# Four of five threshold counts of a top-k search as summed signs on ScalarE

### What does this kernel compute?

```python
logits = jax.nn.relu(jnp.einsum('bqhd,bld->bqhl', qi, ki))
index = jnp.einsum('bqhl,bqh->bql', logits, wi).astype(jnp.float32)
index = jnp.where(admissible[None], index, -jnp.inf)
top_val, sel = lax.top_k(index, topk)
...
s = jnp.einsum('bqkgd,bqnkd->bqkgn', qg, kg).astype(jnp.float32) * (hd ** -0.5)
p = jax.nn.softmax(s, axis=-1).astype(v.dtype)
o = jnp.einsum('bqkgn,bqnkd->bqkgd', p, vg)
```

### What does the change do?

A count becomes a ScalarE pass `Sign(above - index)` with an accumulated sum; the number of keys above the threshold is then (n - sum) / 2. The first four counts of each search are made so, the fifth stays on VectorE. ScalarE makes count i right behind its copies of head i's turned probabilities. VectorE waits for the sum in `search`, makes the small steps and signals the next threshold through the semaphore `aimed`; the steps stand one head later than before, and `keep` and `complete` move likewise.

```diff
+AFTER_TURN = {**{i: ("search", i, 0) for i in range(COUNTS)}, COUNTS: ("keep", 0, 0), COUNTS + 1: ("complete", 0, 0)}
+def reduce_order(t):
+    order, held, ends = [], held_heads(t), (len(groups_of(t)) - 1, len(chunks_of(t)) - 1)
+    for kind, h, c in attention_order(t):
+        order.append((kind, h, c))
+        if searching(t) and (kind, h, c) == ("score", 0, ends[1]):
+            order.append(("begin", 0, 0))
+        if searching(t) and h in (AFTER_TURN if kind == "turn" and c == ends[0] and h + held >= heads_of(t) else ()):
+            order.append(AFTER_TURN[h])
+        if searching(t) and kind == "score" and c == ends[1] and h - held in AFTER_TURN:
+            order.append(AFTER_TURN[h - held])
+    return order
+def counted_order(t):
+    order = []
+    for kind, h, g in copy_order(t):
+        order.append((kind, h, g))
+        if searching(t) and kind == "turn" and g == len(groups_of(t)) - 1 and h < COUNTS - 1:
+            order.append(("count", h, 0))
+    return order
...
+            def count_signs(t, i):
+                n, no = keys_of(t), len([x for x in range(t) if searched(x)])
+                if i == 0:
+                    act.wait_ge(guessed, no + 1)
+                act.wait_ge(aimed, aimed_no(t, i))
+                act.activation(work[:, 0:n], idx_of(t)[:, 0:n], ACT.Sign, bias=above, scale=-1.0, accum_out=signs)\
+                   .then_inc(signs_summed, 1)
...
             def search(t, i):
...
-                if i == 0:
-                    dve.wait_ge(guessed, no + 1)
-                    if t != SAMPLE:
-                        step(dve.memset(idx[0:CHUNK, n - CHUNK:n], MASKED))
                 now, was = counted(t, i)
-                step(dve.tensor_scalar(work[:, 0:n], idx_of(t)[:, 0:n], above, None, ALU.is_gt, ALU.add, accum_out=seen))
-                step(dve.tensor_scalar(now, seen, -AIM, None, ALU.add))
+                if i < COUNTS - 1:
+                    dve.wait_ge(signs_summed, (COUNTS - 1) * no + i + 1)
+                    step(dve.tensor_scalar(now, signs, -0.5, n / 2 - AIM, ALU.mult, ALU.add))
+                else:
+                    step(dve.tensor_scalar(work[:, 0:n], idx_of(t)[:, 0:n], above, None, ALU.is_gt, ALU.add,
+                                           accum_out=seen))
+                    step(dve.tensor_scalar(now, seen, -AIM, None, ALU.add))
...
-                step(dve.scalar_tensor_tensor(out=above, in0=move, scalar=far, in1=above,
-                                              op0=ALU.mult, op1=ALU.add))
+                dve.scalar_tensor_tensor(out=above, in0=move, scalar=far, in1=above, op0=ALU.mult, op1=ALU.add)\
+                   .then_inc(aimed, 1)
+                dve.wait_ge(aimed, aimed_no(t, i + 1))
...
-                    if c == len(chunks_of(t)) - 1 and t != SAMPLE and searched(t + 1):
-                        first = held_heads(t) - 1
-                        if first <= h < first + COUNTS:
-                            search(t + 1, h - first)
-                        if h == first + COUNTS:
-                            keep(t + 1)
-                        if h == AH - 1:
-                            complete(t + 1, 0)
```

More of the change, by code:

```diff
@@ L149, in attention_order, with searching @@
     return order + [("value", *last)]
+def searching(t):
+    return t != SAMPLE and searched(t + 1)
+AFTER_TURN = {**{i: ("search", i, 0) for i in range(COUNTS)}, COUNTS: ("keep", 0, 0), COUNTS + 1: ("complete", 0, 0)}
[17 more added lines that the diff above has]
+    return order
 def copy_order(t):
@@ L358, in hybrid_stream_step @@
         drop8 = sb("drop8", [P, 8])
-        found = sb("found", [P, 17])
+        found = sb("found", [P, 18])
         (total, squares, mean, var, dev, above, slope, flattest, steepest, seen, over, over_was, far, move, gap,
-         any_far, left) = (found[:, i:i + 1] for i in range(17))
+         any_far, left, signs) = (found[:, i:i + 1] for i in range(18))
         bias = sb("bias", [P, NK], BF16)
@@ L448, in hybrid_stream_step @@
         guessed = sem("guessed")
+        aimed = sem("aimed")
+        signs_summed = sem("signs_summed")
         far_ready = sem("far_ready")
@@ L616, in wait_value, with aimed_no @@
                     wait_filled(eng, value_no[no])
+        def aimed_no(t, i):
+            return COUNTS * len([x for x in range(t) if searched(x)]) + i + (t != SAMPLE)
         def last_index(t):
@@ L1316, in attend @@
             def attend(t):
-                for kind, h, g in copy_order(t):
+                for kind, h, g in counted_order(t):
                     if kind == "between":
                         between(h, g)
+                    elif kind == "count":
+                        count_signs(t + 1, h)
                     elif kind == "exp":
@@ L1617, in add_index, with begin_search @@
                 wait_drained(dve, last_index(t))
+            def begin_search(t):
+                n, no = keys_of(t), len([x for x in range(t) if searched(x)])
+                if t != SAMPLE:
+                    dve.wait_ge(index_summed, 2 * (no + 1))
+                    dve.memset(idx[0:CHUNK, n - CHUNK:n], MASKED).then_inc(aimed, 1)
+                    dve.wait_ge(aimed, aimed_no(t, 0))
             def counted(t, i):
@@ L1765, in attend @@
                     dve.wait_ge(ao_stored, 16 * t)
-                for kind, h, c in attention_order(t):
+                for kind, h, c in reduce_order(t):
                     if kind == "between":
                         between(h, c)
+                    if kind == "begin":
+                        begin_search(t + 1)
+                    if kind == "search":
+                        search(t + 1, h)
+                    if kind == "keep":
+                        keep(t + 1)
+                    if kind == "complete":
+                        complete(t + 1, 0)
                     if kind != "score":
```

### What did one profiled run look like?

One profiled execution on the slowest core, in us unless ns is written; L12 is line 12 of the kernel. 1 busy time (PEld: TensorE's weight loads), 2 busy tenths in 40 slices (PEclk: granted clock), 3 DMA queues, 4 the chain that ended last, 5 costly groups with the idle time before them and its releaser, 6 DMA issues.

```text
span 829.7 us, 12299 instructions
## 1 busy us (share of the span) xinstructions
PE 766.2 (92%) x4167; PEld 641.8 (77%) x4167; DVE 484.5 (58%) x1188; ACT 337.0 (41%) x759; POOL 168.0 (20%) x361
## 2 busy tenths in 40 slices
PE   6899989899999898997999999999999999999993
PEld 5688868787878788877788887888788688888882
DVE  6543687979797897889756332323465533332244
ACT  6555565757575665667462111111245210101110
POOL 1332314131302113020203211222240111100111
PEclk9998999999999999999999999999999999999997
DMA  9620030303022010031446112222576632333431
GB/s 295 210 85 23 25 116 16 115 10 103 19 77 79 9 65 29 26 83 46 136 163 156 64 66 70 70 70 70 162 230 194 181 95 90 106 101 126 126 102 38
DMA packets 36863, 79.80 MB, mean 96 GB/s; under 512 B 13712, under 2 KB 14880, under 8 KB 35536
## 3 DMA queue, kind: packets, MB, share of 16 engines
q1 hardware_dynamic: 29968, 59.81, 23.1%
q0 software_dynamic: 6416, 19.31, 7.4%
q10 hardware_dynamic: 432, 0.09, 0.1%
HBM read 58.67 MB, written 20.53 MB: 95 GB/s over the span
## 4 chain that ended last, share of the span: by engine, by line
PE 56%; DVE 22%; DMA 6%; ACT 6%; issue 6%; POOL 2%; DVEq 0%; SPq 0%; ACTq 0%; POOLq 0%
PE bank L909 40%; DVE probs L1781 3%; PE bank L928 3%; DVE work L1632 3%; DMA xT<-turned_x 3%; DVE w_lo L1526 2%; PE bank L1086 2%; PE bank L941 2%; PE bank L1075 2%; DMA turned_x<-xT 1%; DMA stage<-in_w_out 1%; PE bank L1011 1%; DVE idx L1613 1%; DVE work L1667 1%; DVE top L1665 1%
## 5 line engine op out<-in xcount | busy, mean ns | idle before, releaser
L909 PE MATMUL bank<-w_hi,xT 128*128 128x512 f32 (+1 forms) x1040 | 335.9, 392 | 6.8 <-DVE xT L1559 4.0
L909 PEld LDWEIGHTS bank<-w_hi,xT 128*128 128x128 f32 x1040 | 194.6, 190 | 50.7 <-DMA xT<-turned_x 4.8
L909 PE MATMUL bank<-w_lo,xT 128*128 128x512 f32 (+1 forms) x520 | 200.5, 386 | 0.0
L909 PEld LDWEIGHTS bank<-w_lo,xT 128*128 128x128 f32 x520 | 99.0, 190 | 17.2
L1086 PE MATMUL bank<-v_sb,pT 128*128 128x64 f32 x648 | 87.9, 272 | 6.5 <-ACT pT L1334 6.3
L1086 PEld LDWEIGHTS bank<-v_sb,pT 128*128 128x128 f32 x648 | 81.8, 193 | 11.3 <-ACT pT L1334 10.6
L909 PE MATMUL bank<-w_hi,mT 128*128 128x512 f32 x256 | 82.9, 397 | 1.6 <-DVE w_lo L1526 1.6
L1334 ACT COPY pT<-bank 128x384 f32<-128x384 f32 (+3 forms) x108 | 50.7, 476 | 74.2 <-PE bank L1075 72.7
L1075 PE MATMUL bank<-ident,probs 128*128 128x128 f32 (+1 forms) x284 | 47.6, 280 | 17.9 <-ACT probs L1323 17.6
L909 PEld LDWEIGHTS bank<-w_hi,mT 128*128 128x128 f32 x256 | 48.1, 188 | 14.4 <-DVE w_lo L1526 3.2
L1323 ACT ACTIVATE probs<-probs,low 128x128 f32<-128x128 f32 (+7 forms) x60 | 47.9, 799 | 27.0 <-DVE low L1781 27.0
(11 more groups left out here) (231 smaller groups left out, 1246.1 us busy)
## 6 DMA issues: line engine op xcount, KB each, us to landing
xT<-turned_x SPq DMA_DIRECT2D x34, 512.0 KB, 4.0
stage<-in_w_in SPq DMA_DIRECT2D x40, 256.0 KB, 2.8
turned_x<-xT SPq DMA_DIRECT2D x9, 1024.0 KB, 5.2
xin<-in_x_prompt SPq DMA_DIRECT2D x16, 256.0 KB, 3.9
y_row<-in_x_prompt SPq DMA_DIRECT2D x16, 256.0 KB, 5.3
stage<-in_w_out SPq DMA_DIRECT2D x16, 256.0 KB, 3.0
out<-y_row POOLq DMA_DIRECT2D x16, 256.0 KB, 2.4
early<-in_w_in SPq DMA_DIRECT2D x3, 1024.0 KB, 6.8
```

Of the source, the lines that this page charges most:

```text
L909: mm = pe.matmul(out, (lo if which == 2 else hi)[:, k, :], (w_lo if which == 1 else w_hi)[slot][:, k, 0:width], start=(i == 0), stop=(i == ...
```

### How long did it take before?

| | |
|---|---|
| time, median of 3 runs | 830.8 us (829.52 to 831.72) |
| profiled execution, its span | 829.7 us |
| TensorE matmul busy | 766.2 us (92%) |
| VectorE busy | 484.5 us (58%) |
| ScalarE busy | 337.0 us (41%) |
| GpSimd busy | 168.0 us (20%) |
| TensorE busy from 90 to 400 us | 281.52 of 310 us |
| VectorE busy from 90 to 400 us | 259.98 of 310 us |
| ScalarE busy from 90 to 400 us | 196.02 of 310 us |

### What was expected?

TensorE was taken as the bound: 2 us won in the last searching tile, 14 us of new waits in six earlier tiles replacing most of 13 us, 3 us staying; about 1 us longer in sum, so 832 us, range 824 to 838 us.

### Faster or slower?

The kernel now needs 3.8% more time.

| | before | after |
|---|---|---|
| time, median | 831.26 us (829.52 to 833.68) | 864.09 us (862.04 to 864.66) |
| profiled execution, its span | 829.7 us | 863.1 us |
| TensorE matmul busy, 4,167 matmuls each | 766.2 us | 780.7 us |
| VectorE busy | 484.5 us | 458.1 us |
| ScalarE busy | 337.0 us | 363.3 us |

The kernel became slower: the ratio is 1.0385, with a 95% interval of 1.0365 to 1.0405. VectorE was relieved by 26 us and ScalarE was given 26 us. Of the 33.4 us between the two profiled spans, 14.5 us are longer busy time of TensorE for the same matmuls, and 18.9 us are more idle time (82.4 against 63.5 us, span less busy time). Nearly all of it lies in the attention tiles: from the first scaling of attended rows to the last, the kernel before took 359.6 us and the kernel after 390.9 us.

The account below looks back on a forecast made before the run.

Parts of the forecast that it names:

- TensorE sets the end: From 90 to 400 us TensorE is busy for all but some 28 us, so its waits decide the time.
- the fourth count during each of the first six searches: ScalarE, six tiles before the last searching one: the fourth count delays the next exponential, some 2.3 us a tile, 14 us.
- the four counts of the last search: Last searching tile: each ScalarE count holds up TensorE by about 1.25 us, 5 to 5.5 us together.
- 2 us were to be won there: Last searching tile: 5 to 5.5 us of waiting for counts replaces 7.2 us of present waits.
- The 7.2 us that the forecast set against the counts: TensorE's present waits that the prediction assigned to the last searching tile.
- of the old waits for exponentials and copies only 3 us would stay: Six earlier tiles: new waiting replaces most other TensorE waits, 13 us or so, of which perhaps 3 us stay.
- the forecast's terms: TensorE waits: 2 us won in the last searching tile, 14 us new before it, 3 of 13 us staying.
- The sum: Whole kernel: the gains and losses in TensorE's waits together make it about 1 us longer.
- the way to a slower end: ScalarE's threshold waits also delay later copies and the last search steps: 1 us more a tile, about 838 us.
- 28 counts would take over 30 us off VectorE: VectorE loses 28 counts of about 1.1 us each at 896 keys, over 30 us in all.

### Why was the prediction wrong?

The forecast was 832 us, about as before, with a range up to 838 us; the changed kernel took 864.1 us. The main cause of the loss is where two kinds of step were put in the engines' fixed orders, not what they cost: the counts, the fourth of each search above all, stood on ScalarE ahead of exponentials that TensorE awaited, and the dropping of surplus keys stood on VectorE behind the subtraction of the turned index queries, for whose input VectorE stood idle (3.77 us at the end of the four-block tile). With the counts moved behind the exponentials and the dropping back ahead of that step, and all four counts still on ScalarE, the kernel took 826.8 us, 0.9956 times the kernel before.

- That TensorE sets the end, and that its waits price the change: right as far as it went, as it left out the speed of the matmuls behind a wait. Of the 33.4 us between the profiled spans, 18.9 us are more idle time of TensorE.
- That the fourth count during each of the first six searches would hold up TensorE by some 2.3 us, 14 us in all, because its threshold had to wait for a reduction and the small steps: right in mechanism and in sum. The six waits measured 3.14, 3.04, 2.94, 2.37, 2.04 and 1.28 us, 14.8 us together. With the counts behind the exponentials none of the waits for exponentials was over 1.0 us.
- That the four counts of the last search would cost 5 to 5.5 us: right, 5.1 us (1.59, 1.17, 1.18 and 1.17 us). But 2 us were to be won there, and none was: all waits for exponentials of that tile came to 6.5 us, against 6.2 us before. The 7.2 us that the forecast set against the counts began in the tile ahead and held every wait, not only those by a count.
- That of the old waits for exponentials and copies only 3 us would stay: mis-sized. All such waits came to 29.8 us; less the 14.8 and 5.1 us of the counts, 9.9 us stayed. With that the sum of these waits rose by 7.2 us, from 22.6 us, and not by 1 us (by 2 us, if the forecast's terms are added as they stand).
- The sum put the later dropping at nothing, without a reason. Late search steps stood in the forecast only as the way to a slower end, through ScalarE's waits, at 1 us a tile and 838 us. But the dropping was late by its own place: TensorE's wait for the scaled attended rows rose from 0.5 to 9.9 us, and 2.3 us more fell on a subtraction behind the scaling. With the dropping alone moved ahead of the subtraction again the first wait was back at 0.5 us, the second was gone, and the kernel took 850.0 us, 14 us less. With the new order alone, and every count on VectorE, it took 845.5 us against 830.0 us before: 15.5 us for the order of VectorE's steps.
- The step that failed most: the sum counted waits at their length and took TensorE's speed as given. The same 4,167 matmuls took 14.5 us longer, while the granted clock stood at 0.50 in the attention tiles for some 38 us against some 3 us, in stretches that followed single waits of 1.34 to 3.14 us. The mean clock was 0.967 against 0.985. This is the largest part of the loss, larger than the 7.2 us of waits for exponentials and copies or the 9.4 and 2.3 us behind the late dropping.
- That 28 counts would take over 30 us off VectorE: it was 26 us, as the count was priced at 896 keys for every search. The relief could buy only what was waited for: the kernel with both moves was 0.4% faster than the one before, and how much of that the relief gave was not tried apart. That ScalarE was given too much is ruled out: in the kernel with both moves it had 360.3 us to do, nearly the same as the 363.3 us of the slow one.

How the loss divides between a wait and the clock behind it was read from busy times; no kernel kept TensorE busy through a wait to try it. Nor does the low clock go wait by wait: with the dropping alone put back the waits for the scaled rows fell from 9.9 to 0.5 us, and the clock still stood at 0.50 for some 38 us.

### What carries over to other kernels?

When work moves to an engine that runs its program in order, ask of each new step what stands behind it and who awaits that: a step with a wait of its own belongs behind the instruction that the bottleneck engine needs next, and a step whose inputs are ready belongs ahead of one that will block. Moving steps to fit a new hand-over is a change of its own, and is priced apart from the work that moves. Price a long wait of TensorE, here those of 2 us and more, at its length and the slower matmuls behind it.

### What did the runs show of the hardware?

The granted clock fell behind single waits of TensorE: in the searches it went to 0.50 for some 3 us or more behind each of the waits of 2.02 to 3.15 us that the traces of the changed kernel and of its variants show, while in the kernel before waits of 1.54 and 1.55 us some 4 us apart left it at 1.00. The Trainium skill, "TensorE: Matmul & The Clock Gate", in "The HAM clock gate", gives 1.2 GHz as the gate's lower level and 2.4 GHz as its upper one; this case's 0.50 and 1.00, with 1.05 against 0.60 us for the same four matmuls, agree. The length of one wait does not settle it. In the changed kernel the clock fell behind a wait of 1.34 us and stayed at 1.00 behind waits of 1.63, 1.59 and 1.51 us. In the kernel with both moves it fell behind waits of only 0.89 and 0.80 us, with TensorE busy for 2.31 of the 4 us around them, as these windows of it show.

```profile
98.00:102.00 4.00, 2.31 (x20) 1.00 0.01 2
103.00:105.00 2.00, 1.83 (x10) 0.50 0.10 29
```

A count by signs took a little longer than ScalarE's plain pass over the same 896 values: 1.05 us with the threshold as its bias, against 0.95 us, as these groups of ScalarE from 278 to 300 us of the changed kernel show (busy, mean ns of one, idle before). No table load was added: both kernels have two.

```profile
L1387 ACT ACTIVATE work<-idx,found 128x896 f32<-128x896 f32 x4 | 4.2, 1048 | 1.3 <-DVE found L1706 1.3
L1441 ACT ACTIVATE work<-idx 128x896 f32<-128x896 f32 x1 | 1.0, 954 | 0.0
```
